# A streaming encoder step on eight cores: the gate function as one ScalarE instruction, up-projection tiles in groups, and a re-planned order

## The chip, the cores and the metric

The kernel runs as one program on the 8 cores of one Trainium2 chip. Each core has a TensorE (PE), a VectorE (DVE), a ScalarE (ACT), a GpSimd (POOL) and a SyncE (SP, which here only issues transfers), and 16 DMA engines. The metric is the device time of the slowest core, in microseconds (us). The median of three runs before the change is 2775.67 us (2774.83 to 2777.96).

## The reference, cut to what matters

One layer over a prompt of 4 x 8192 tokens and a decoding batch of 32 x 16 tokens. The layer normalises, projects, runs latent attention with 8 heads (block-causal, chunks of 64) beside a gated linear recurrence over 512 channels, joins both in an output projection, and then runs a gated feed-forward block with a convolution of width 3 over time:

```python
    o_rg = h.astype(x.dtype) * jax.nn.gelu(rg_gate)
    x = x + jnp.concatenate([o_mla, o_rg], axis=-1) @ w_out
    # gated ConvFFN
    up = rmsnorm(x, norm_ffn_g) @ w_ffn_up  # (B, T, 2*FF_DIM), FF_DIM = 2816
    upc, new_ff_buf = causal_dwconv(up, ff_buf, w_ffn_conv, b_ffn_conv)
    x = x + (jax.nn.gelu(upc[..., :FF_DIM]) * upc[..., FF_DIM:]) @ w_ffn_down
```

`jax.nn.gelu` is here its tanh form: gelu(x) = 0.5 x (1 + tanh(0.79788 (x + 0.044715 x^3))).

## The kernel before, in words

**Tiling.** A pair of cores shares one of the four prompts. Each core builds keys and values for all 16 blocks of 512 tokens (b = 0 to 15), and owns every second block: for its 8 own blocks (k = 0 to 7) it computes queries, attention over all keys so far, the output projection and the feed-forward block. The work of own block k grows with k, since its attention reads 4k+4 pairs of key tiles for each of 8 heads (1152 steps in all, one exponential of up to 128x1024 for each, L1591). Channels of the recurrence and of the feed-forward block lie on partitions, tokens in the free dimension.

**Threads and a planner.** Each engine's work is written as several threads (generators): X reads and transposes the input, K makes keys and values, Q queries, R the recurrence, S and V the two attention products, F the output projection and the feed-forward products, T, G and H the convolution and the gate, D and E the decoding batch. At build time a planner (`plan`, with the class `Stand`) simulates the five engines with a cost for each instruction. On each engine it picks, among the pieces whose inputs are ready, the one with the smallest priority; the priorities come from the dictionary `PRI` (one number for the offset or the stretch of each thread). The result is one fixed order of instructions for each engine, written out before the program runs; PSUM banks are dealt out by the same simulation. A DMA's modelled time is its bytes over `RATE`, 1.6 times as much where the innermost dimension has 128 elements.

**The feed-forward block** (22 pairs of channel tiles; pair j has the gate half, `isb` = 0, and the value half, `isb` = 1). The weight tile of 256 KB is loaded (`F_sp`), 8 matmuls of 512 columns fill one PSUM bank (L1877). ScalarE writes the first tap of the convolution and the bias from PSUM to SBUF (Identity, L1930), VectorE adds the second and third tap, reading the bank again (L1946, L1951), after which the bank is free. In own block 7 one more small instruction adds the halo that the decoding threads computed (L1957). The gate function of a pair is then: Square on ScalarE (L1966), a fused add and multiply on VectorE (L1987), Tanh on ScalarE (L1972), while GpSimd multiplies the gate half by the value half (L1979); VectorE's last fused instruction (L1999) writes the pair in bf16 into `HT`, which the down-projection (L1896) reads. The value half carries the factor 0.5 through its scaled weights. The accumulators have two buffers for each half (`ACA`, `ACB`) and the gate two more (`GF`).

**The recurrence** (thread R, 16 blocks x 4 channel tiles): projection (L1495), four convolution taps and a cast on VectorE (L1398, L1404, L1410), two gate products, Tanh, Exp and Square on ScalarE, a Sqrt over two tiles (L1317, which stands in another activation table than Exp and Tanh, so that a table load of ScalarE precedes it and the next Exp), and a scan on VectorE. Own blocks add a gate product (L1520) with the same Square, fused, Tanh, fused, fused sequence (L1325 to L1464).

**Start.** The weights of the feed-forward block are cast from f32 to bf16 through DRAM by GpSimd's queue (`W_gp`, 76 casts of 256 KB written each); cast i is held until input tile t has been squared. The end: the decoding batch (thread E) runs its up-projection beside the last attention, its down-projection beside the last feed-forward block.

## Time and profile before

| | |
|---|---|
| median of 3 runs | 2775.67 us |
| the profiled execution's own time | 2794.59 us |
| its span, slowest core (core 7) | 2793.5 us |
| spans of the 8 cores | 2752.4 to 2793.5 us |
| busy: PE, DVE, ACT, POOL | 2467.1 (88%), 1873.1 (67%), 2116.2 (76%), 725.8 us (26%) |
| mean granted clock of TensorE, core 7 | 0.954 of full |

The page's 40 slices show each engine's busy share over time, in tenths, 69.8 us a slice:

```
PE   3556777999999999999999999999999999999796
DVE  2566669877976698558765586555765556576784
ACT  2456557768876898788977999779997889987452
PEclk9789889999999999999999999999999999999998
DMA  9999955767556656574557555575555776677754
```

A busy PE includes pipeline time, so that 9 does not say that it runs at its peak. PEclk is the granted clock in tenths. DMA is the mean share of the 16 DMA engines.

### The profile page before, as it was taken

Reading aid. Unit: us, or ns where it says so; the run is one execution under the profiler, and the core shown is the slowest. Engines: PE = TensorE matmul, PEld = TensorE weight load, DVE = VectorE, ACT = ScalarE, POOL = GpSimd, SP = SyncE. Lnnn points to the kernel's source line nnn. Section 1 sums busy time; section 2 is a strip of 40 time slices with the busy share of each in tenths; the row PEclk is TensorE's granted clock in tenths of the full one; section 3 lists DMA queues with packets and bytes.
Section 4 is the critical chain, followed back from the end, with each engine's and each line's share of the span. In section 5 each row is a group of like instructions: output and inputs, shape, how many; then the busy total and the mean of one; then the engine's idle time right before and its main releaser. Section 6 shows DMA issues by size and latency. Waiting matters only on the chain.

```text
span 2793.5 us, 71257 instructions; the slowest of 8 cores (2752.4 to 2793.5 us)
## 1 busy us (share of the span) xinstructions
PE 2467.1 (88%) x22440; PEld 1526.8 (55%) x22440; DVE 1873.1 (67%) x3391; ACT 2116.2 (76%) x3140; POOL 725.8 (26%) x1363
## 2 busy tenths in 40 slices
PE   3556777999999999999999999999999999999796
PEld 2323433565456645664566645665457666657545
DVE  2566669877976698558765586555765556576784
ACT  2456557768876898788977999779997889987452
POOL 4434313422231223122222222122221122221232
PEclk9789889999999999999999999999999999999998
DMA  9999955767556656574557555575555776677754
GB/s 163 168 160 172 162 139 119 195 162 200 153 148 172 185 152 174 151 208 128 157 163 198 161 154 165 140 208 152 138 141 152 189 170 152 140 213 211 217 175 125
DMA packets 292740, 463.21 MB, mean 166 GB/s; under 512 B 47580, under 2 KB 131356, under 8 KB 291672
## 3 DMA queue, kind: packets, MB, share of 16 engines
q1 hardware_dynamic: 274376, 429.70, 56.4%
q0 software_dynamic: 18000, 28.94, 8.4%
q8 instruction: 193, 3.16, 0.5%
q14 instruction: 171, 1.40, 0.2%
HBM read 438.81 MB, written 70.13 MB: 182 GB/s over the span
## 4 chain that ended last, share of the span: by engine, by line
PE 67%; DMA 9%; ACT 7%; issue 7%; DVE 6%; POOL 3%; SPq 2%; DVEq 0%; ACTq 0%; POOLq 0%
PE PSA L1877 16%; PE PSA L1896 10%; PE PSA L1580 8%; PE PSA L1658 8%; PE PSA L1581 7%; PE PSA L1855 3%; ACT PT L1591 3%; PE PSA L1495 3%; DMA XT<-xp 3%; DMA WR<-wrgx_s 2%; PE PSA L996 2%; DMA vs_s<-VX 2%; DMA CKVB<-cckv 1%; PE PSA L1196 1%; POOL ACB L1979 1%
## 5 line engine op out<-in xcount | busy, mean ns | idle before, releaser
L1591 ACT ACTIVATE PT<-PSA 128x1024 bf16<-128x1024 f32 (+2 forms) x1152 | 1108.8, 994 | 226.6 <-PE PSA L1581 194.9
L1877 PE MATMUL PSA<-XN2T,WF 128*128 128x512 bf16 x2816 | 685.2, 386 | 19.9 <-DVE ACA L1951 6.3
L1580 PE MATMUL PSA<-QT,KX 128*128 128x512 bf16 (+1 forms) x1152 | 439.1, 381 | 100.8 <-ACT PT L1591 89.4
L1658 PEld LDWEIGHTS PSA<-VS,PT 128*128 128x128 bf16 x8832 | 401.6, 98 | 229.9 <-issue 55.8
L1658 PE MATMUL PSA<-VS,PT 128*128 128x65 bf16 x8832 | 436.4, 194 | 24.7 <-DVE PT L1600 12.4
L1979 POOL TENSOR_TENSOR ACB<-ACB,ACA 128x512 f32<-128x512 f32 x176 | 259.4, 1474 | 666.0 <-DVE ACB L1951 584.3
L1581 PE MATMUL PSA<-QT,KX 128*128 128x512 bf16 (+2 forms) x1152 | 432.1, 375 | 0.0
L1877 PEld LDWEIGHTS PSA<-XN2T,WF 128*128 128x128 bf16 x2816 | 259.1, 99 | 304.4 <-issue 72.5
L1896 PE MATMUL PSA<-WF,HT 128*128 128x256 bf16 x2816 | 352.4, 275 | 9.3 <-DVE HT L1999 7.7
L1896 PEld LDWEIGHTS PSA<-WF,HT 128*128 128x128 bf16 x2816 | 268.5, 99 | 59.4 <-issue 11.6
L1580 PEld LDWEIGHTS PSA<-QT,KX 128*128 128x128 bf16 x1152 | 113.3, 98 | 204.5 <-issue 155.9
L1930 ACT ACTIVATE ACA<-PSA,CST 128x512 f32<-128x512 f32 x176 | 137.8, 783 | 39.1 <-PE PSA L1877 27.6
L1930 ACT ACTIVATE ACB<-PSA,CST 128x512 f32<-128x512 f32 x176 | 137.5, 781 | 32.3 <-PE PSA L1877 23.6
L1404 DVE SCALAR_TENSOR_TENSOR XC<-RX,CST,XC 128x512 f32<-128x512 f32 (+1 forms) x204 | 152.3, 747 | 10.0 <-DVE XC L1404 0.5
L1946 DVE SCALAR_TENSOR_TENSOR ACA<-PSA,CST,ACA 128x511 f32<-128x511 f32 x176 | 130.8, 743 | 41.7 <-ACT ACA L1930 36.9
L1999 DVE SCALAR_TENSOR_TENSOR HT<-GF,ACB 128x512 bf16<-128x512 f32 x176 | 122.4, 696 | 49.0 <-ACT GF L1972 36.3
L1946 DVE SCALAR_TENSOR_TENSOR ACB<-PSA,CST,ACB 128x511 f32<-128x511 f32 x176 | 130.6, 742 | 33.2 <-ACT ACB L1930 32.8
L1987 DVE SCALAR_TENSOR_TENSOR GF<-GF,ACA 128x512 f32<-128x512 f32 x176 | 130.1, 739 | 24.0 <-ACT GF L1966 22.9
L1581 PEld LDWEIGHTS PSA<-QT,KX 128*128 128x128 bf16 x1152 | 113.7, 99 | 55.8 <-issue 7.0
L1972 ACT ACTIVATE GF<-GF 128x512 f32<-128x512 f32 x176 | 111.8, 635 | 36.7 <-DVE GF L1987 36.4
L1951 DVE SCALAR_TENSOR_TENSOR ACB<-PSA,CST,ACB 128x510 f32<-128x510 f32 x176 | 130.9, 744 | 7.9
L1951 DVE SCALAR_TENSOR_TENSOR ACA<-PSA,CST,ACA 128x510 f32<-128x510 f32 x176 | 130.8, 743 | 7.6
(323 smaller groups left out, 3792.1 us busy)
## 6 DMA issues: line engine op xcount, KB each, us to landing
WF<-wup_s SPq DMA_DIRECT2D x352, 256.0 KB, 3.0
WF<-wdn_s SPq DMA_DIRECT2D x160, 256.0 KB, 3.2
VS<-vs_s SPq DMA_DIRECT2D x288, 132.0 KB, 3.2
KX<-kn_s SPq DMA_DIRECT2D x288, 128.0 KB, 3.3
KX<-kr_s SPq DMA_DIRECT2D x288, 128.0 KB, 3.7
XT<-xp SPq DMA_DIRECT2D x64, 512.0 KB, 9.0
WR<-wrgx_s SPq DMA_DIRECT2D x68, 256.0 KB, 4.6
WF<-wout_s SPq DMA_DIRECT2D x64, 256.0 KB, 4.9
```

The source lines that it names most:

```text
L1404: q.e.scalar_tensor_tensor(out=x, in0=r_x(c, b)[:, :, j:j + L], scalar=w[:, j:j + 1], in1=x, op0=ALU.mult, op1=ALU.add).then_inc(*R_dve.ma ...
L1580: q.e.matmul(PSP[p][:, 0:n0], KX[i % 3][:, tt * 128:(tt + 1) * 128], QT[:, h, l0:512], start=True, stop=True)
L1581: q.e.matmul(PSP[p][:, n0:n0 + n1], KX[i % 3][:, (tt + 1) * 128:(tt + 2) * 128], QT[:, h, l1:512], start=True, stop=True).then_inc(*A_qk.m ...
L1591: q.e.activation(out=PT[m % 3][:, 0:n0 + n1], in_=PSP[banks.of("s", k, h, u)][:, 0:n0 + n1], func=AF.Exp, scale=SCALE).then_inc(*A_act.mar ...
L1658: e = q.e.matmul(PS[a][:, s * 128:s * 128 + 65], PT[m % 3][:, o + s * 128 - l:o + s * 128 - l + 128], VS[i % 3][:, 2 * u % 8 + x, 0:65], s ...
L1877: i = q.e.matmul(PS[p], WF[w % 5][:, c * 128:(c + 1) * 128], XN2T[:, c, :], start=c == 0, stop=c == 7)
L1896: i = q.e.matmul(PS[p][:, s % 2 * 256:s % 2 * 256 + 256], HT[:, j, s * 128:(s + 1) * 128], WF[w % 5][:, j % 4 * 256:j % 4 * 256 + 256], st ...
L1930: i = q.e.activation(out=t_out(k, j, isb)[:], in_=PS[p], func=AF.Identity, scale=CST[:, C_FCW + ch * 3 + 2:C_FCW + ch * 3 + 3], bias=CST[: ...
L1946: q.e.scalar_tensor_tensor(out=ac[:, 1:512], in0=PS[p][:, 0:511], scalar=CST[:, C_FCW + ch * 3 + 1:C_FCW + ch * 3 + 2], in1=ac[:, 1:512], ...
L1951: q.e.scalar_tensor_tensor(out=ac[:, 2:512], in0=PS[p][:, 0:510], scalar=CST[:, C_FCW + ch * 3:C_FCW + ch * 3 + 1], in1=ac[:, 2:512], op0= ...
L1979: q.e.tensor_tensor(out=ACB[j % 2][:], in0=ACB[j % 2][:], in1=ACA[j % 2][:], op=ALU.mult).then_inc(*G_pool.mark("ab", k, j))
L1987: q.e.scalar_tensor_tensor(out=g, in0=g, scalar=1.0 / GC1, in1=ACA[j % 2][:], op0=ALU.add, op1=ALU.mult).then_inc(*G_dve.mark("g1", k, j))
```

## The change

ScalarE's own function for the tanh form of gelu replaces Square, Tanh and the fused instructions around them, both in the feed-forward block and in the recurrence's gate. The up-projection's order is no longer pair by pair: in own blocks 0 to 6 it goes in groups of 4, 4, 4, 4, 3 and 3 pairs, first the group's gate halves, then its value halves, and ScalarE runs the Gelus of a group one behind the other; own block 7 keeps groups of one. In own blocks 1 to 6 the first tap of the value halves moves from ScalarE to VectorE. GpSimd's product of the two halves now writes `HT` itself. `ACA` has five buffers and `GF` is gone (the norm's scratch tiles lie in `ACA`). In the recurrence's first two blocks the first tap and the cast move from VectorE to ScalarE. The eight casts of the output weights are held one for each input tile in place of two. Weight DMAs are written with flat rows of 1024 elements. The decoding batch's convolution runs over all 102 columns in one instruction in place of two, its last product in three in place of one, and one GpSimd instruction applies the factor 0.5. The planner's costs, `RATE` and most of `PRI` have new values, and the planner now charges a table load by the order it has chosen. The halo instruction of own block 7 waits for the tap before it.

```diff
-PRI = dict(e=0.012, o=0.061, x=-0.100, k=0.000, q=0.000, r=0.245, r2=0.305, rf=0.234, fo=0.147, fo1=0.168,
-           fu=0.250, fu1=0.480, fd=0.750, fd1=0.240, xl=-0.093, wl=-0.099, dec=6.514, eu=7.641, eu1=0.424, ed=8.347,
-           av=0.018, al=-0.077)
+PRI = dict(rg=0.363, e=-0.029, o=0.061, x=-0.113, k=-0.009, q=0.016, r=0.143, r2=0.292, rf=0.234, fo=0.147,
+           fo1=0.069, fu=0.185, fu1=0.48, fd=0.719, fd1=0.24, xl=-0.467, wl=-0.19, dec=6.509, eu=7.641, eu1=0.423,
+           ed=8.368, av=0.018, al=-0.212)
+EARLY = 2
...
-RATE = 255e3
+RATE = 243e3
...
+    def up_order(sizes):
+        out, j0 = [], 0
+        for n_ in sizes:
+            out += [(j_, s_) for s_ in range(2) for j_ in range(j0, j0 + n_)]
+            j0 += n_
+        return out
+    GROUPS = [(4, 4, 4, 4, 3, 3)] * (NOWN - 1) + [(1,) * NPAIR]
+    UPO = [up_order(x) for x in GROUPS]
...
         for i, x in enumerate(CASTS):
-            t = 2 + i // 2 if i < 16 else 10 + (i - 16) // 4
+            t = 2 + i // 1 if i < 8 else 8 + (i - 8) // 4
...
-                q.e.dma_start(out=WR[i % 3][:], in_=wrgg_s[:, c]).then_inc(*L_wr.mark(i))
+                q.e.dma_start(out=flat(WR[i % 3][:]), in_=flat(wrgg_s[:, c])).then_inc(*L_wr.mark(i))
...
+                    if b < EARLY:
+                        if n:
+                            q.wait_ge(*R_dve.at("v0", n - 1))
+                        q.wait_ge(*R_act.at("rx", n))
+                        q.wait_ge(*R_pool.at("hi", n))
+                        q.e.activation(out=XC[:], in_=RX[:, c % 2, 0:512], func=AF.Identity,
+                                       scale=CST[:, C_RGW + c * 4:C_RGW + c * 4 + 1],
+                                       bias=CST[:, C_RGB + c:C_RGB + c + 1]).then_inc(*R_act.mark("t0", n))
+                        yield r_pri(b, c, 0.1)
+                        q.wait_ge(*R_dve.at("t", n, 3))
+                        if n:
+                            q.wait_ge(*R_pe.at("i", n - 1))
+                        q.e.copy(out=XCB[:], in_=XC[:]).then_inc(*R_act.mark("xcb", n))
+                        yield r_pri(b, c, 0.15)
...
-                        q.e.activation(out=GS[n % 2][:], in_=GS[n % 2][:], func=AF.Tanh,
-                                       scale=GC1 * GC2).then_inc(*R_act.mark("gt", n))
-                        yield r_pri(b, 2 * cp, 0.9)
+                        q.e.activation(out=GS[n % 2][:], in_=PS[banks.of("rg", n)], func=AF.Gelu_apprx_tanh
+                                       ).then_inc(*R_act.mark("gg", n))
+                yield r_pri(b, 2 * cp, 0.5)
         q.wait_ge(*R_dve.at("v0", 67))
...
-                                             op1=ALU.mult).then_inc(*R_dve.mark("g2", n))
-                    yield r_pri(b, c, 0.95)
-                    q.wait_ge(*R_dve.at("g2", n))
+                    q.wait_ge(*R_act.at("gg", n))
                     q.wait_ge(*R_dve.at("sc", n))
                     if b >= 5:
                         q.wait_ge(*F_pe.at("wf", WFI[b // 2 - 2, "o", 3, 1]))
-                    q.e.scalar_tensor_tensor(out=CATR[b // 2 % 2][:, c, :], in0=RV[:, c % 2, :], scalar=0.5, in1=g,
-                                             op0=ALU.mult, op1=ALU.mult).then_inc(*R_dve.mark("cat", n))
-                    yield r_pri(b, c, 0.95)
...
     def t_out(k, j, isb):
-        return (ACB if isb else ACA)[j % 2]
-    def t_free(q, m, isb):
...
+        m = k * NPAIR + j
+        return ACB[m % 2] if isb else ACA[m % 5]
+    def t_free(q, k, j, isb):
+        m = k * NPAIR + j - (2 if isb else 5)
+        if m >= 0:
+            q.wait_ge(*G_pool.at("h", *UPS[m]))
+        if (k, j, isb) == (0, 0, 0):
+            q.wait_ge(*D_dve.at("qth"))
+        q.wait_ge(*F_pe.at("wf", WFI[k, "u", j, isb]))
+    def on_dve(k, isb):
+        return isb == 1 and 1 <= k < NOWN - 1
     def T_scalar(q):
-        for m, (k, j) in enumerate(UPS):
-            for isb in range(2):
-                ch = j + 22 * isb
-                p = banks.of("u", k, j, isb)
-                t_free(q, m, isb)
-                if m == 0 and isb == 0:
-                    q.wait_ge(*D_dve.at("qth"))
-                q.wait_ge(*F_pe.at("wf", WFI[k, "u", j, isb]))
-                i = q.e.activation(out=t_out(k, j, isb)[:], in_=PS[p], func=AF.Identity,
-                                   scale=CST[:, C_FCW + ch * 3 + 2:C_FCW + ch * 3 + 3],
-                                   bias=CST[:, C_FCB + ch:C_FCB + ch + 1])
+        for k, j, isb in UPX:
+            ch = j + 22 * isb
+            p = banks.of("u", k, j, isb)
+            if not on_dve(k, isb):
+                t_free(q, k, j, isb)
                 if k == NOWN - 1:
                     q.wait_ge(*K_pool.at("krb", NBLK))
-                    i = q.e.copy(out=UHP[:, ch, :], in_=PS[p][:, 510:512])
-                i.then_inc(*T_act.mark("i", k, j, isb))
-                yield f_pri(k, "u", j)
+                    q.e.copy(out=UHP[:, ch, :], in_=PS[p][:, 510:512])
+                q.e.activation(out=t_out(k, j, isb)[:], in_=PS[p], func=AF.Identity,
+                               scale=CST[:, C_FCW + ch * 3 + 2:C_FCW + ch * 3 + 3],
+                               bias=CST[:, C_FCB + ch:C_FCB + ch + 1]).then_inc(*T_act.mark("i", k, j, isb))
+                yield f_pri(k, "u", j, isb)
     def T_vec(q):
-        for k, j in UPS:
-            for isb in range(2):
-                ch = j + 22 * isb
-                p = banks.of("u", k, j, isb)
-                ac = (ACB if isb else ACA)[j % 2]
+        for k, j, isb in UPX:
+            ch = j + 22 * isb
+            p = banks.of("u", k, j, isb)
+            ac = t_out(k, j, isb)
+            if on_dve(k, isb):
+                t_free(q, k, j, isb)
+                q.e.tensor_scalar(out=ac[:], in0=PS[p], scalar1=CST[:, C_FCW + ch * 3 + 2:C_FCW + ch * 3 + 3],
+                                  scalar2=CST[:, C_FCB + ch:C_FCB + ch + 1], op0=ALU.mult,
+                                  op1=ALU.add).then_inc(*T_dve.mark("c0", k, j, isb))
+                yield f_pri(k, "u", j, isb)
+                q.wait_ge(*T_dve.at("c0", k, j, isb))
+            else:
                 q.wait_ge(*T_act.at("i", k, j, isb))
-                q.e.scalar_tensor_tensor(out=ac[:, 1:512], in0=PS[p][:, 0:511],
-                                         scalar=CST[:, C_FCW + ch * 3 + 1:C_FCW + ch * 3 + 2], in1=ac[:, 1:512],
-                                         op0=ALU.mult, op1=ALU.add).then_inc(*T_dve.mark("c1", k, j, isb))
-                yield f_pri(k, "u", j)
-                q.wait_ge(*T_dve.at("c1", k, j, isb))
-                q.e.scalar_tensor_tensor(out=ac[:, 2:512], in0=PS[p][:, 0:510],
-                                         scalar=CST[:, C_FCW + ch * 3:C_FCW + ch * 3 + 1], in1=ac[:, 2:512],
-                                         op0=ALU.mult, op1=ALU.add).then_inc(*T_dve.mark("c2", k, j, isb))
-                yield f_pri(k, "u", j)
-                if k == NOWN - 1:
-                    q.wait_ge(*E_dve.at("tp", j, isb))
-                    q.e.tensor_tensor(out=ac[:, 0:2], in0=ac[:, 0:2], in1=HTP[:, ch, :],
-                                      op=ALU.add).then_inc(*T_dve.mark("c3", k, j, isb))
-                    yield f_pri(k, "u", j)
+            q.e.scalar_tensor_tensor(out=ac[:, 1:512], in0=PS[p][:, 0:511],
+                                     scalar=CST[:, C_FCW + ch * 3 + 1:C_FCW + ch * 3 + 2], in1=ac[:, 1:512],
+                                     op0=ALU.mult, op1=ALU.add).then_inc(*T_dve.mark("c1", k, j, isb))
+            yield f_pri(k, "u", j, isb)
+            q.wait_ge(*T_dve.at("c1", k, j, isb))
+            q.e.scalar_tensor_tensor(out=ac[:, 2:512], in0=PS[p][:, 0:510],
+                                     scalar=CST[:, C_FCW + ch * 3:C_FCW + ch * 3 + 1], in1=ac[:, 2:512],
+                                     op0=ALU.mult, op1=ALU.add).then_inc(*T_dve.mark("c2", k, j, isb))
+            yield f_pri(k, "u", j, isb)
+            if k == NOWN - 1:
+                q.wait_ge(*E_dve.at("tp", j, isb))
+                q.wait_ge(*T_dve.at("c2", k, j, isb))
+                q.e.tensor_tensor(out=ac[:, 0:2], in0=ac[:, 0:2], in1=HTP[:, ch, :],
+                                  op=ALU.add).then_inc(*T_dve.mark("c3", k, j, isb))
+                yield f_pri(k, "u", j, isb)
     def G_scalar(q):
-        for m, (k, j) in enumerate(UPS):
-            if m >= 2:
-                q.wait_ge(*G_dve.at("h", *UPS[m - 2]))
-            q.wait_ge(*T_dve.at("c3" if k == NOWN - 1 else "c2", k, j, 0))
-            q.e.activation(out=GF[j % 2][:], in_=ACA[j % 2][:], func=AF.Square).then_inc(*G_act.mark("sq", k, j))
-            yield f_pri(k, "u", j)
-    def H_scalar(q):
...
+        for k in range(NOWN):
+            j0 = 0
+            for n in GROUPS[k]:
+                js = range(j0, j0 + n)
+                j0 += n
+                for j in js:
+                    q.wait_ge(*T_dve.at("c3" if k == NOWN - 1 else "c2", k, j, 0))
+                for j in js:
+                    q.e.activation(out=t_out(k, j, 0)[:], in_=t_out(k, j, 0)[:],
+                                   func=AF.Gelu_apprx_tanh).then_inc(*G_act.mark("g", k, j))
+                yield f_pri(k, "u", js[-1], 0)
     def G_gp(q):
         for k, j in UPS:
-            q.wait_ge(*T_dve.at("c3" if k == NOWN - 1 else "c2", k, j, 1))
-            q.e.tensor_tensor(out=ACB[j % 2][:], in0=ACB[j % 2][:], in1=ACA[j % 2][:],
-                              op=ALU.mult).then_inc(*G_pool.mark("ab", k, j))
-            yield f_pri(k, "u", j)
-    def G_vec(q):
...
-    def H_vec(q):
...
+            if j == 0:
+                q.wait_ge(*(F_pe.at("wf", WFI[k - 1, "d", 3, 5]) if k else D_pe.at("uk", 3)))
             if j < 8:
                 q.wait_ge(*W_xm.at(k, 2 + j // 4))
                 q.wait_ge(*F_dve.at("xf", k, 2 + j // 4))
-            q.wait_ge(*G_act.at("th", k, j))
-            q.wait_ge(*G_pool.at("ab", k, j))
-            q.e.scalar_tensor_tensor(out=HT[:, j, :], in0=GF[j % 2][:], scalar=1.0, in1=ACB[j % 2][:], op0=ALU.add,
-                                     op1=ALU.mult).then_inc(*G_dve.mark("h", k, j))
-            yield f_pri(k, "u", j)
+            q.wait_ge(*G_act.at("g", k, j))
+            q.wait_ge(*T_dve.at("c3" if k == NOWN - 1 else "c2", k, j, 1))
+            q.e.tensor_tensor(out=HT[:, j, :], in0=t_out(k, j, 0)[:], in1=t_out(k, j, 1)[:],
+                              op=ALU.mult).then_inc(*G_pool.mark("h", k, j))
+            yield f_pri(k, "u", j, 1)
...
+            q.e.tensor_scalar(out=ACD[1], in0=ACD[1], scalar1=0.5, scalar2=1.0, op0=ALU.mult,
+                              op1=ALU.mult).then_inc(*E_pool.mark("hb", j))
+            q.wait_ge(*E_pool.at("hb", j))
             q.e.tensor_tensor(out=ACD[1], in0=ACD[1], in1=ACD[0], op=ALU.mult).then_inc(*E_pool.mark("ab", j))
             yield e_pri("u", j)
         s1 = STD[:ND, 3:4]
...
+                q.e.tensor_scalar(out=ACD[isb], in0=UD[isb][:, 2:104], scalar1=w[:, 2:3],
+                                  scalar2=CST[:, C_FCB + ch:C_FCB + ch + 1], op0=ALU.mult,
+                                  op1=ALU.add).then_inc(*E_dve.mark("t0", j, isb))
                 yield e_pri("u", j)
                 q.wait_ge(*E_dve.at("t0", j, isb))
-                for ac, u, L in views:
-                    i = q.e.scalar_tensor_tensor(out=ac, in0=u[:, :, 1:1 + L], scalar=w[:, 1:2], in1=ac, op0=ALU.mult,
...
+            own = [x[:, 0:72].rearrange("p (g w) -> p g w", w=18)[:, :, 0:16] for x in (GD, ACD[1])]
+            hal = [x[:, 72:102] for x in (GD, ACD[1])]
+            q.e.scalar_tensor_tensor(out=HTD[:, j, 0:64].rearrange("p (g l) -> p g l", g=4), in0=own[0], scalar=1.0,
+                                     in1=own[1], op0=ALU.add, op1=ALU.mult)
+            for t in range(2):
+                i = q.e.scalar_tensor_tensor(out=HTD[:, j, 64 + t:80:2], in0=hal[0][:, t:30:4], scalar=1.0,
+                                             in1=hal[1][:, t:30:4], op0=ALU.add, op1=ALU.mult)
+            i.then_inc(*E_dve.mark("h", j))
             yield e_pri("u", j)
...
```

## Rows read from the trace of the kernel before

**Rows 1.** Busy time by stretch, core 7: stretch, length, PE, PEld, DVE, ACT, POOL, PEclk, DMA share, GB/s.

```profile
0.00:350.00 350.00, 203.86 (x1436) 115.04 (x1436) 198.55 (x370) 170.28 (x293) 135.26 (x328) 0.86 0.97 165
350.00:490.00 140.00, 105.13 (x613) 49.30 (x614) 111.98 (x174) 93.26 (x136) 38.04 (x54) 0.87 0.54 130
490.00:2590.00 2100.00, 1998.22 (x19303) 1261.88 (x19301) 1420.92 (x2560) 1766.86 (x2521) 497.60 (x913) 0.98 0.62 168
2634.00:2740.00 106.00, 96.82 (x491) 47.95 (x492) 91.73 (x170) 61.19 (x131) 32.59 (x22) 0.97 0.57 167
```

**Rows 2.** The same view, two stretches inside own block 0's up-projection, and a late one.

```profile
430.00:460.00 30.00, 22.96 (x100) 9.31 (x97) 29.09 (x45) 20.18 (x32) 10.83 (x13) 0.94 0.39 114
460.00:490.00 30.00, 21.24 (x123) 10.17 (x123) 28.33 (x41) 20.56 (x29) 15.31 (x21) 0.87 0.74 135
...
1960.00:2030.00 70.00, 62.94 (x578) 33.91 (x576) 50.75 (x81) 69.00 (x95) 15.58 (x17) 1.00 0.50 139
```

**Rows 3.** What TensorE waited for: us in total, times, longest; stretch 490 to 2590 us.

```profile
PE PSA L1580 <- ACT PT L1591: 55.0, 79, 1.8
```

**Rows 4.** The same view, stretch 0 to 490 us.

```profile
PE PSA L683 <- DVE XNP L653: 37.9, 5, 17.1
```

**Rows 5.** Groups of instructions on VectorE and GpSimd: busy us, mean ns, idle before.

```profile
L1951 DVE SCALAR_TENSOR_TENSOR ACB<-PSA,CST,ACB 128x510 f32<-128x510 f32 x176 | 130.9, 744 | 7.9
L1987 DVE SCALAR_TENSOR_TENSOR GF<-GF,ACA 128x512 f32<-128x512 f32 x176 | 130.1, 739 | 24.0 <-ACT GF L1966 22.9 <-issue 0.3
L1999 DVE SCALAR_TENSOR_TENSOR HT<-GF,ACB 128x512 bf16<-128x512 f32 x176 | 122.4, 696 | 49.0 <-ACT GF L1972 36.3 <-POOL ACB L1979 11.8 <-issue 0.2
L1398 DVE TENSOR_SCALAR XC<-RX,CST 128x512 f32<-128x512 f32 x64 | 35.9, 561 | 37.6 <-ACT RX L1285 36.0 <-issue 0.3
...
L1979 POOL TENSOR_TENSOR ACB<-ACB,ACA 128x512 f32<-128x512 f32 x176 | 259.4, 1474 | 666.0 <-DVE ACB L1951 584.3 <-DVE ACB L1957 77.1 <-ACT CKV L757 4.3
```

**Rows 6.** Instructions of VectorE one by one, own block 7: start us, length us, instruction.

```profile
2701.15 0.68 DVE L1999 SCALAR_TENSOR_TENSOR HT<-GF,ACB 128x512 bf16<-128x512 f32 x1
...
2702.67 0.75 DVE L1951 SCALAR_TENSOR_TENSOR ACB<-PSA,CST,ACB 128x510 f32<-128x510 f32 x1
2703.33 0.15 DVE L1957 TENSOR_TENSOR ACB<-ACB,KRAW 128x2 f32<-128x2 f32 x1
...
2705.57 0.68 DVE L1999 SCALAR_TENSOR_TENSOR HT<-GF,ACB 128x512 bf16<-128x512 f32 x1
```

**Rows 7.** Own block 7: the instructions of lines 1999 and 1877, duration min/median/max, first and last start.

```profile
L1999 DVE SCALAR_TENSOR_TENSOR HT<-GF,ACB x22: 676/681/693, 2644.2 to 2746.4; 128x512 bf16<-128x512 f32 x22
...
L1877 PE MATMUL PSA<-XN2T,WF x352: 376/379/631, 2634.1 to 2728.5; 128*128 128x512 bf16 x176
```

**Rows 8.** Groups of instructions on ScalarE: busy us, mean ns, idle before.

```profile
L1930 ACT ACTIVATE ACB<-PSA,CST 128x512 f32<-128x512 f32 x176 | 137.5, 781 | 32.3 <-PE PSA L1877 23.6 <-DVE HT L1999 6.8
L1972 ACT ACTIVATE GF<-GF 128x512 f32<-128x512 f32 x176 | 111.8, 635 | 36.7 <-DVE GF L1987 36.4
...
L1966 ACT ACTIVATE GF<-ACA 128x512 f32<-128x512 f32 x176 | 111.6, 634 | 5.6 <-DVE ACA L1951 2.8 <-DVE ACA L1957 2.6
L1317 ACT ACT_TABLE_LOAD x34 | 43.6, 1283 | 5.0 <-DVE RX L1419 4.5
```

**Rows 9.** ScalarE around a Sqrt, then TensorE in the same microseconds: start, length, instruction.

```profile
1894.74 1.28 ACT L1317 ACT_TABLE_LOAD   x1
1896.04 1.15 ACT L1317 ACTIVATE RX<-RX,CON 128x1024 f32<-128x1024 f32 x1
1897.20 1.28 ACT L1591 ACT_TABLE_LOAD   x1
...
1899.67 0.38 PE L1580 MATMUL PSA<-QT,KX 128*128 128x512 bf16 x1 [1.05 <-ACT PT L1591]
```

**Rows 10.** The page's count of DMA packets, and one line of its DMA issues.

```profile
DMA packets 292740, 463.21 MB, mean 166 GB/s; under 512 B 47580, under 2 KB 131356, under 8 KB 291672
...
WR<-wrgx_s SPq DMA_DIRECT2D x68, 256.0 KB, 4.6
```

212 lines of the change are left out of this document (84 added, 128 removed).

## The prediction

> **What bounds the kernel now.** I read the busy times by stretch first, since an average over the whole says little here [rows 1]. Three regimes show. From 0 to 350 us the DMA engines are busy 97% of the time while TensorE works 203.9 of 350 us: input, casts of the weights and spills come in no faster, and TensorE is short of work. From 490 to 2590 us TensorE works 1998.2 of 2100 us: it is the bound, with 101.8 us of gaps in all, at a clock of 0.98. Between and after (350 to 490, and 2634 to 2740 us) TensorE has 34.9 and 9.2 us of gaps and VectorE is the busiest partner: in own block 0's up-projection it works 57.4 of 60 us while TensorE works 44.2 [rows 2], and in own block 7's, with no attention left beside it, its instructions stand shoulder to shoulder [rows 6]. So the question for each edit is which of TensorE's gaps it closes; TensorE's own work is not touched by any. Next I read what TensorE waited for. In the long middle the largest entry is the score product (L1580), which waits for ScalarE's exponential to free its banks: 55.0 us in 79 waits [rows 3]. In the start it is the transposed input, 37.9 us in 5 waits [rows 4], behind the input's DMA.
>
> **The gate function on VectorE.** For each of the 176 pairs two fused instructions go: 739 and 696 ns [rows 5], together 1.44 us, 253 us over the kernel. Added on VectorE are 132 first taps (22 pairs x own blocks 1 to 6). The trace has none from PSUM with two column operands: a TENSOR_SCALAR of that shape from SBUF takes 561 ns, a fused tap from PSUM 744 ns [rows 5]; I take 0.75, near the second, since the source is what they share, so 132 x 0.75 = 99 us (74 to 99 us by the two rows, and an eighth more if the second operand costs what the first row cannot show). VectorE falls from 1873 us by about 150, and more with the recurrence's gate.
>
> Where VectorE binds, that is time. Own block 7: a pair takes 2705.57 - 2701.15 = 4.42 us of VectorE now [rows 6]. The two fused instructions go, 1.3 us of it at their overlapped pace. The halo instruction gets a wait: now it starts 0.66 us after a tap of 0.75 us, before that tap has ended [rows 6]; I add 0.15 us twice for each pair. That leaves about 3.4 us a pair, 22 us less over 22 pairs, but TensorE becomes the bound before that: of 2634 to 2740 us it idles 9.2 us [rows 1], and until the last pair at 2746.4 us [rows 7] a few more, since the last up matmul starts at 2728.5 us and the down-projection then waits for the last pairs. What is late next is the tail behind the last value tile: one tap on ScalarE, two on VectorE, the halo, and now GpSimd's product, 1.47 us [rows 5], where the 0.7 us instruction stood. I take -14 us, bounds 0 and -22.
>
> Own block 0 keeps its first taps on ScalarE, so the same 1.4 us a pair goes, 31 us of VectorE between 400 and 540 us, where it is full. TensorE's gap there is 15.8 us in 430 to 490 us [rows 2], 34.9 us in the wider stretch [rows 1]. I take -14 us, bounds 0 and -31.
>
> **ScalarE in the middle.** Removed: 132 first taps x 0.781 = 103 us, and one of Square and Tanh for 176 pairs, 112 us [rows 8], if Gelu takes what Tanh takes on the same tile (635 ns; I take that, the two functions around it differ by 1 ns; bounds 0.6 and 0.8, the longest 512-column form being 0.78). The recurrence's gate loses 32 more instructions of some 0.6 us. Added: table loads. A load takes 1.283 us [rows 8]. Gelu stands apart from Exp, or the planner would not group it: 6 groups x 7 own blocks x 2 loads = 84 at most, one more for each of the 16 gate pairs behind Sqrt, two at the end: 102 x 1.283 = 131 us. In own block 7 the decoding batch's small Tanhs are over when its Gelus begin, so none are forced there. Net about -103 - 112 - 19 + 131 = -103 us, and 11 us back in the first two recurrence blocks, so -92 of 2116 us. In 1960 to 2030 us ScalarE works 69.0 of 70 us and TensorE 62.9 [rows 2]: there relief is time. TensorE's waits for it are 55.0 us in the middle [rows 3]; bounds 0 and -55. I take -25, since ScalarE's load falls by a twentieth, which does not end a wait but thins it.
>
> Against it stands what a group does to the exponentials. A group is a load, four Gelus, a load: 1.28 + 4 x 0.635 + 1.28 = 5.1 us without one. The nearest row is a Sqrt between two loads, from 1894.74 to 1898.48 us, 3.7 us; TensorE idled 1.05 us of it [rows 9]. A group falls inside the up-projection, whose matmuls need no exponential and can be put there, so I take 0.3 us for each of the 42 groups, +13 us; bounds 0 and 2.4 us (5.1 less the 2.7 us that TensorE covered in that row), +101 us. Middle net: -12 us.
>
> On the price of a load rows and rule differ. The rows show the load 1.28 us long, the Sqrt 0.02 us behind it, and the next load 0.01 us behind the Sqrt [rows 9]. The Trainium skill, page "ScalarE: Activation LUTs", section "What ACT_TABLE_LOAD costs", adds a drain of about 1.38 us to each switch, 2.66 us in all. By that, 102 switches would cost ScalarE 141 us more, and its load would rise above that of before; it speaks against this change, and is a rival below.
>
> **Edits with little in them.** Flat rows for weights: if the recurrence's weight loads moved as 256-byte rows now, 68 loads of 1024 rows would alone make 69,632 packets under 512 B; the page counts 47,580 in the whole kernel [rows 10]. So they are merged already and I price the edit at nothing; it only removes the planner's 1.6-fold charge. Fewer casts early (by tile 7, 6 are released in place of 12) and input loads planned earlier: total DMA work stays, the order improves for the input; against 37.9 us of waits [rows 4] I take -5, bounds -38 and +15 (weights that then come late for own block 0). The decoding convolution drops 132 small VectorE instructions and gets 44, GpSimd 22 more; it runs from 2463 us beside attention, where VectorE has slack: nothing. GpSimd's 176 products are as many as before, 259 us [rows 5], on an engine busy a quarter of the time, but each now stands between the taps and the down-projection; its cover is the rest of the up-projection. The rest of `PRI` has no price that the trace shows; it widens the range.
>
> **Sum.** -14 - 14 - 12 - 5 = -45 us. The profiled execution took 2794.59 us (span 2793.5), so it would become 2749.6. It lies 18.9 us above the median of the runs; taken off that median, 2775.67 - 45 = 2730.7 us.
>
> **The rivals.**
> *More than the sum.* The waits for ScalarE go wholly (-30 more) and the new plan fills part of the first 350 us (-20 more): -95, 2681 us. For it: TensorE idles 146 us in those 350 [rows 1], and banks that the recurrence's gate held for VectorE come free at ScalarE. Against it: DMA at 97%.
> *Only the end.* The other relief is hidden, because TensorE works 95% of the middle [rows 1] and thinner waits are taken up by others: -14, 2762 us.
> *No change.* The plan loses in the middle what the ends win: within 0.2%, 5.5 us, which is about what a measurement of this kernel can tell from no change.
> *Groups starve TensorE (slower).* A group stops the exponentials, the score banks stay full, and the value halves must wait for Gelu and for two buffers, so the up-projection has no free bank to fill the hole. At 2.4 us a group instead of 0.3 it is +88 on the -45: +43, 2819 us. It decides from (45 + 13) / 42 = 1.4 us a group on. For it: the idle of 1.05 us in the shorter Sqrt hole [rows 9]. Against it: the up-projection there needs only VectorE.
> *A switch costs more than its row (slower).* If each load held ScalarE 1.38 us longer, uncovered, two for each of 42 groups add 116 us: +71, 2847 us. Against it: the gap of 0.02 us [rows 9]. That is the page's rule on the drain.
> *It doesn't do what it says:* for the flat rows I hold that for sure; it costs nothing.
>
> **How the numbers follow.** Forecast 0.42, more 0.22, only the end 0.13, no change 0.05, starved 0.15, costlier switch 0.03. Faster 0.77, same 0.05, slower 0.18. Cases of both signs are there; the forecast's own range is 2708 to 2752 us (its terms each half way to a bound). For 8 in 10 I take 2672 to 2790 us: it holds the first four cases, leaves the starved ones out, and stops short of all bounds taken together.
>
> **What would show it.** Right: in own block 7 the products into `HT` at TensorE's pace, the last about 15 us earlier behind the first up matmul; VectorE near 1.65 ms and ScalarE near 2.02 ms busy; about 172 table loads of 1.28 us with nothing behind them; TensorE's waits for the exponential in the middle near 40 us; as many DMA packets under 512 B as before. Wrong: waits of 1.4 us or more at L1580 around each group of Gelus, gaps before up matmuls that wait for VectorE's value taps or GpSimd's product, a first FFN that starts later because its weights do, or first taps from PSUM of over 0.9 us.

## The result, and the profile after

The changed kernel takes 2746.29 us (median; the least is 2741.03) against 2775.67 us: the ratio is 0.9896, with a 95% interval from 0.9867 to 0.9925. That is 29 us less; 45 us less had been forecast. The profiled execution took 2743.33 us, so it stands 3 us below its median, while that of before stood 18.9 us above its own. In some executions, whatever the kernel, the four cores of one half of the chip (0 to 3, or 4 to 7) run at a lower granted clock and end later: the ratios leave such executions out, and since cores 4 to 7 did so mildly in the profile of before (2785 us at a clock of 0.954 on their mean, against 2757 us at 0.962 on cores 0 to 3), its steps are read on cores 0 to 3.

The page of the changed kernel: span, engines, DMA packets, and one line of its DMA issues.

```profile
span 2742.0 us, 69628 instructions; the slowest of 8 cores (2707.1 to 2742.0 us)
PE 2407.2 (88%) x22061; PEld 1518.1 (55%) x22440; DVE 1691.9 (62%) x3001; ACT 2056.4 (75%) x2915; POOL 709.3 (26%) x1385
...
DMA packets 292729, 463.12 MB, mean 169 GB/s; under 512 B 47580, under 2 KB 131356, under 8 KB 291672
...
WR<-wrgx_s SPq DMA_DIRECT2D x68, 256.0 KB, 4.2
```

VectorE fell from 1873 to 1692 us, ScalarE from 2116 to 2056, and the packets under 512 B are as many as in [rows 10] to the last one. (TensorE's records lack 379 of 22440 matmuls here, so its busy sum reads low: the same order of instructions with all records, in the first experiment below, has 2440.0 us.)

The stretches of [rows 1], now on core 2, in the same columns.

```profile
0.00:350.00 350.00, 171.31 (x1113) 91.59 (x1130) 162.24 (x296) 155.63 (x270) 123.34 (x300) 0.76 0.92 152
350.00:490.00 140.00, 120.20 (x816) 65.78 (x832) 108.44 (x175) 108.69 (x154) 42.28 (x73) 0.95 0.55 138
490.00:2590.00 2100.00, 1984.15 (x19303) 1277.07 (x19640) 1327.03 (x2363) 1732.90 (x2362) 504.60 (x971) 0.99 0.64 173
2590.00:2742.00 152.00, 131.58 (x833) 83.67 (x840) 94.25 (x169) 59.20 (x131) 39.08 (x42) 0.93 0.58 175
```

The first line is worse than before: TensorE works 171.3 us where it worked 203.9 (209.2 on the same core 2), at a clock of 0.76 where it was 0.86 (0.83 on core 2), and the DMA share is 0.92 where it was 0.97. Everything gained comes after 350 us. To see how much in which step, I took four moments from the traces of all 8 cores of either kernel: the first up matmul of own block 0, the last down matmul of own block 0, the last one of own block 6, and the end. Means over the cores, in us:

| | to the first up matmul | own block 0 | own blocks 1 to 6 | rest | sum |
|---|---|---|---|---|---|
| before, cores 0 to 3 | 387 | 205 | 1963 | 203 | 2757 |
| before, all cores | 391 | 205 | 1971 | 203 | 2771 |
| after, all cores | 412 | 200 | 1926 | 191 | 2728 |
| difference from before, cores 0 to 3 | +25 | -4 | -38 | -12 | -29 |
| forecast | -5 | -14 | -12 | -14 | -45 |

Against all cores of before the differences would sum to 43 us while the medians differ by 29. Against its cores 0 to 3 they sum to 29 us, as the medians do: most of the excess lies in the start and the middle, where cores 4 to 7 of before took 396 and 1979 us.

The groups that answer to [rows 5] and [rows 8]: ScalarE's table loads (first four), its Gelus, VectorE's new first tap, GpSimd's product.

```profile
L1606 ACT ACT_TABLE_LOAD x68 | 87.2, 1283 | 1.2
L1991 ACT ACT_TABLE_LOAD x43 | 55.2, 1283 | 4.3 <-DVE ACA L1971 3.2 <-DVE ACA L1978 0.4
L1353 ACT ACT_TABLE_LOAD x34 | 43.6, 1283 | 26.4 <-PE PSA L1535 21.2 <-DVE RX L1446 5.0
...
L1991 ACT ACTIVATE ACA<-ACA 128x512 f32<-128x512 f32 x176 | 98.5, 619 | 3.1 <-DVE ACA L1978 2.6
...
L1959 DVE TENSOR_SCALAR ACB<-PSA,CST 128x512 f32<-128x512 f32 x132 | 106.4, 806 | 41.3 <-PE PSA L1890 38.1
L2004 POOL TENSOR_TENSOR HT<-ACA,ACB 128x512 bf16<-128x512 f32 x176 | 227.4, 1293 | 651.3 <-DVE ACB L1971 367.3
```

With 24 loads on other lines there are 169 loads (172 forecast), each 1.283 us. A Gelu takes 619 ns (635 taken), a first tap 806 ns (750 taken), the product 1293 ns (1474 taken).

What TensorE waited for in the middle, 600 to 2500 us: total, times, longest. The first line is of the kernel before, the others of the changed one.

```profile
PE PSA L1580 <- ACT PT L1591: 52.5, 76, 1.8
...
PE PSA L1595 <- ACT PT L1606: 24.9, 49, 2.0
PE PSA L1596 <- ACT PT L1606: 7.1, 13, 1.2
PE PSA L1231 <- DVE QT L1200: 5.9, 6, 1.3
PE PSA L1890 <- DVE ACB L1971: 5.2, 10, 1.3
```

In this stretch the line of [rows 3] went from 52.5 us in 76 waits to 24.9 in 49, and 7.1 us more stand on a second line of the score product. The new wait, an up matmul behind VectorE's value taps, is 5.2 us in all.

One group of Gelus: ScalarE, then TensorE in the same microseconds (start, length, instruction).

```profile
1902.26 1.01 ACT L1606 ACTIVATE PT<-PSA 128x1024 bf16<-128x1024 f32 x1
1903.29 1.28 ACT L1991 ACT_TABLE_LOAD   x1
1904.59 2.19 ACT L1991 ACTIVATE ACA<-ACA 128x512 f32<-128x512 f32 x4
1906.80 1.28 ACT L1606 ACT_TABLE_LOAD   x1
1908.09 1.02 ACT L1606 ACTIVATE PT<-PSA 128x1024 bf16<-128x1024 f32 x1
...
1905.19 1.89 PE L1890 MATMUL PSA<-XN2T,WF 128*128 128x512 bf16 x8
1906.92 0.60 PE L1040 MATMUL PSA<-KTC,W_UKP 128*128 128x512 bf16 x2
1907.35 1.89 PE L1890 MATMUL PSA<-XN2T,WF 128*128 128x512 bf16 x8
1909.26 0.38 PE L1595 MATMUL PSA<-QT,KX 128*128 128x512 bf16 x1
```

For 4.8 us (1903.29 to 1908.09) no exponential runs, and TensorE fills the hole without a gap, with up matmuls above all. The loads have 0.01 and 0.02 us behind them; behind each of the 168 loads that another instruction of ScalarE follows in this trace it starts within 0.013 us. The drain of about 1.38 us per switch that the Trainium skill, page "ScalarE: Activation LUTs", section "What ACT_TABLE_LOAD costs", adds does not show; the trace disagrees.

Own block 7 in either role, now on core 2: durations min/median/max, first and last start.

```profile
L1890 PE MATMUL PSA<-XN2T,WF x343: 378/379/635, 2604.8 to 2688.4; 128*128 128x512 bf16 x172
...
L2004 POOL TENSOR_TENSOR HT<-ACA,ACB x22: 1262/1271/1276, 2612.2 to 2696.8; 128x512 bf16<-128x512 f32 x22
```

The last product into `HT` starts 2696.8 - 2604.8 = 92.0 us behind the first up matmul; before it was 2746.4 - 2634.1 = 112.3 [rows 7]. That is 20 us earlier. (On core 2 of before the two starts were 2712.3 and 2600.8 us, 111.5 us apart.)

### The profile page after: what moved, and what is told of

Its sections match the earlier page's. It is cut to its first block, busy times and chain, and to the rows that moved or that the text cites. A ratio compares the mean times of both kernels' runs of the same rounds, so it can differ in the third digit from the quotient of the medians.

```text
span 2742.0 us, 69628 instructions; the slowest of 8 cores (2707.1 to 2742.0 us)
## 1 busy us (share of the span) xinstructions
PE 2407.2 (88%) x22061; PEld 1518.1 (55%) x22440; DVE 1691.9 (62%) x3001; ACT 2056.4 (75%) x2915; POOL 709.3 (26%) x1385
## 2 busy tenths in 40 slices
DMA packets 292729, 463.12 MB, mean 169 GB/s; under 512 B 47580, under 2 KB 131356, under 8 KB 291672
## 4 chain that ended last, share of the span: by engine, by line
PE 67%; DMA 11%; ACT 7%; issue 7%; DVE 5%; POOL 2%; SPq 1%; DVEq 0%; ACTq 0%; POOLq 0%; another core or an unknown queue 0%
PE PSA L1890 17%; PE PSA L1909 10%; PE PSA L1596 8%; PE PSA L1673 8%; PE PSA L1595 6%; PE PSA L1869 4%; PE PSA L1510 3%; ACT PT L1606 3%; DMA XT<-xp 3%; DMA kn_s<-KP 2%; PE PSA L1535 2%; PE PSA L1013 2%; DMA TABK<-tabk 1%; PE PSA L1213 1%; PE PSA L1040 1%
## 5 line engine op out<-in xcount | busy, mean ns | idle before, releaser
L1890 PE MATMUL PSA<-XN2T,WF 128*128 128x512 bf16 x2717 | 661.3, 383 | 27.2 <-DMA WF<-wup_s 9.7
L1595 PE MATMUL PSA<-QT,KX 128*128 128x512 bf16 (+1 forms) x953 | 359.1, 377 | 71.4 <-ACT PT L1606 63.0
L2004 POOL TENSOR_TENSOR HT<-ACA,ACB 128x512 bf16<-128x512 f32 x176 | 227.4, 1293 | 651.3 <-DVE ACB L1971 367.3
L1909 PE MATMUL PSA<-WF,HT 128*128 128x256 bf16 x2816 | 345.7, 273 | 1.0 <-POOL HT L2004 0.7
L651 ACT ACTIVATE XNP<-XT 128x1024 bf16<-128x1024 f32 x64 | 67.9, 1060 | 109.3 <-DMA XT<-xp 105.4
L1959 DVE TENSOR_SCALAR ACB<-PSA,CST 128x512 f32<-128x512 f32 x132 | 106.4, 806 | 41.3 <-PE PSA L1890 38.1
L1510 PE MATMUL PSA<-XNT,WR 128*128 128x512 bf16 x427 | 111.2, 396 | 18.7 <-ACT RV L1334 16.5
L1440 DVE SCALAR_TENSOR_TENSOR RV<-RV,XC 128x512 f32<-128x512 f32 (+1 forms) x68 | 46.5, 683 | 93.4 <-ACT RV L1334 93.3
```

The source lines that it names most:

```text
L1510: i = q.e.matmul(PS[p][:, 0:N], WR[w % 3][:, k, :], xs[:, k, :], start=k == 0, stop=k == 7)
L1595: q.e.matmul(PSP[p][:, 0:n0], KX[i % 3][:, tt * 128:(tt + 1) * 128], QT[:, h, l0:512], start=True, stop=True)
L1890: i = q.e.matmul(PS[p], WF[w % 5][:, c * 128:(c + 1) * 128], XN2T[:, c, :], start=c == 0, stop=c == 7)
L1909: i = q.e.matmul(PS[p][:, s % 2 * 256:s % 2 * 256 + 256], HT[:, j, s * 128:(s + 1) * 128], WF[w % 5][:, j % 4 * 256:j % 4 * 256 + 256], st ...
L2004: q.e.tensor_tensor(out=HT[:, j, :], in0=t_out(k, j, 0)[:], in1=t_out(k, j, 1)[:], op=ALU.mult).then_inc(*G_pool.mark("h", k, j))
```

## The experiments

Every kernel ran in 5 rounds beside the kernel before; ratios below are to it, with their intervals. Each edit of the source also makes the planner write a new order, with priorities that were chosen for another kernel. Except for the flat rows, where the order was held, every price below contains that too, and no run separates it. My theory after the result: the middle gained because ScalarE lost the value taps, and could lose them only because Gelu had emptied VectorE; the start lost because ScalarE got the first two recurrence blocks' first tap and cast.

**The flat rows alone.** The weights' DMAs go back to the unflattened form, in the same order.

```
-            q.e.dma_start(out=flat(wrgx_s[:, c]), in_=flat(w_rgx_d[:, c])).then_inc(*L_rgx.mark(c))
+            q.e.dma_start(out=wrgx_s[:, c], in_=w_rgx_d[:, c]).then_inc(*L_rgx.mark(c))
```

> The changed kernel with the weight DMAs written as eight rows of 128 elements again (the rotary table's stays flat), the planner's price held so that every engine's order is instruction for instruction the changed kernel's. If the flat rows are the same transfers, the time stays at 2746 us within the runs' spread of some 8 us and the packets under 512 B stay at 47580. Rival: the rows are real; the 104 recurrence loads then come as 256-byte rows, packets under 512 B rise by some 100,000, and the first 350 us, where DMA is over 90% busy, grow by 10 us or more.

Ratio 0.9901 [0.9881, 0.9921], middle 1929 us, and again 47580 packets under 512 B. The edit moves nothing; it also serves as a second measurement of the changed kernel (first up matmul at 414 us).

**The old priorities.**

```
-PRI = dict(rg=0.363, e=-0.029, o=0.061, x=-0.113, ... xl=-0.467, wl=-0.19, dec=6.509, ...
+PRI = dict(rg=0.7, e=0.012, o=0.061, x=-0.100, ... xl=-0.093, wl=-0.099, dec=6.514, ...
```

> The changed kernel with the priorities of the kernel before (the gate product's at its former 0.7). Theory: the middle's gain (own block 0's last down matmul to own block 6's, 1983 us before and 1923 us after on core 7) comes from the removed VectorE and ScalarE work, and the start's loss (first up matmul 400 us before, 417 us after on core 7) from the new order. Then the middle stays within 15 us of 1923 us, the first up matmul comes before 400 us, and the time is 2730 to 2746 us. Rival: the new order made the middle's gain; the middle goes back to 1960 us or more and the time to 2770 us.

Ratio 0.9888 [0.9867, 0.9909]. The middle is 19 us longer (1945) and the rest 9 shorter (182); the start is as late (410), not before 400 us as I expected. In sum no gain of the new numbers can be measured, and the late start is not theirs.

**Gelu without the value taps.** All first taps of the up-projection stay on ScalarE.

```
     def on_dve(k, isb):
-        return isb == 1 and 1 <= k < NOWN - 1
+        return False
```

> The changed kernel with the value halves' first tap of own blocks 1 to 6 back on ScalarE: 132 x 0.78 = 103 us more for ScalarE, 106 us less for VectorE, neither full on average. If ScalarE is what the middle waits for, the wait of the score product for the exponential (32 us in 490 to 2540 us) rises to 50 us or more and the time by 15 to 40 us. Rival: VectorE's relief was the gain; then less VectorE work helps or changes nothing, -10 to +5 us.

Ratio 1.0079 [1.0062, 1.0095]: slower than before, 51 us above the changed kernel (more than the 40 us that I allowed), and all of it in the middle (1981 us; start, own block 0 and rest are 412, 201, 191). Its engines, and TensorE's wait for the exponential from 600 to 2500 us:

```profile
PE 2454.0 (88%) x22440; PEld 1525.2 (55%) x22440; DVE 1588.1 (57%) x2869; ACT 2141.1 (77%) x3048; POOL 704.7 (25%) x1385
...
PE PSA L1595 <- ACT PT L1606: 55.3, 70, 3.2
```

VectorE has 285 us less to do than before and the middle is 18 us longer: VectorE's relief buys nothing there by itself, while ScalarE at 2141 us is 25 us above before.

**The value taps without Gelu**, on the kernel before.

```
+                if isb and 1 <= k < NOWN - 1:
+                    t_free(q, m, isb)
...
+                    q.e.tensor_scalar(out=ac[:], in0=PS[p], scalar1=CST[:, C_FCW + ch * 3 + 2:C_FCW + ch * 3 + 3],
+                                      scalar2=CST[:, C_FCB + ch:C_FCB + ch + 1], op0=ALU.mult,
+                                      op1=ALU.add).then_inc(*T_dve.mark("c0", k, j, isb))
```

> The kernel before with one edit alone: the value halves' first tap of own blocks 1 to 6 on VectorE (132 instructions of 0.8 us), the gate function as it was. The reverse edit in the changed kernel cost 50 us. Theory: ScalarE's relief is the gain and VectorE's room, which the gate edit made, is needed for it: VectorE then has 4.4 + 0.8 us a pair in the up-projection. In the middle VectorE has 32% idle on average, so some of the gain comes without the gate edit: 10 to 30 us faster, ratio 0.989 to 0.997. Rival: VectorE was full where it counts, ratio above 1.0. Rival 2: the gate edit is worth nothing and the tap alone gives all, ratio 0.98 to 0.985.

Ratio 1.0092 [1.0068, 1.0116]: slower too, where I expected it faster. On its cores 4 to 7 the middle takes 1991 us, 28 more than before, and VectorE works 1360 us from 600 to 2500 us (core 7) where it worked 1276, ScalarE 1532 where it worked 1619:

```profile
600.00:2500.00 1900.00, 1781.97 (x17330) 1117.01 (x17328) 1359.52 (x2328) 1531.56 (x2128) 433.50 (x791) 0.99 0.60 165
```

Put beside each other: neither edit 1.000, the change without the value taps 1.0079, value taps alone 1.0092, both 0.9896. The second of these is not Gelu alone: it holds the rest of the change too, with its later start and its shorter end. The middle by itself reads 1963, 1981, 1991 and 1926 us: the value taps cost 28 us in the kernel before and win 55 in the changed one. No sum of one-at-a-time prices could give that.

**Groups of two.** 35 more groups outside own block 7, 70 more loads, 90 us more of ScalarE.

```
-    GROUPS = [(4, 4, 4, 4, 3, 3)] * (NOWN - 1) + [(1,) * NPAIR]
+    GROUPS = [(2,) * 11] * (NOWN - 1) + [(1,) * NPAIR]
```

> The changed kernel with eleven groups of two pairs in own blocks 0 to 6 in place of 4, 4, 4, 4, 3, 3: 35 groups more, up to 70 table loads of 1.28 us more (90 us of ScalarE), each hole in the exponentials 3.8 us in place of 5.1. If a hole costs TensorE what my forecast took (0.3 us), and loads cost only their length, +10 us, at most +20. Rival: a switch starves TensorE by 1.4 us or more; then +50 us or more. A third: smaller groups free banks and buffers earlier and it is faster.

Ratio 0.9991 [0.9966, 1.0016], so 0.0095 x 2776 = 26 us above the changed kernel (by the two intervals some 16 to 37), 0.76 us a group: more than my +20, less than the rival's +50. Almost the whole gain of the change hangs on the grouping. But where the 26 us arise isn't shown. The middle is 18 us shorter (1907) and the rest 43 longer (233), and the holes are as well filled as before: from the last exponential ahead of a group of Gelus to the next one behind it TensorE idles 0.2 us on the mean, over 38 holes of 5.3 us in the changed kernel and over 67 holes of 4.8 us here (means over cores 1, 3, 5, 7, 500 to 2500 us).

**More switches on the kernel before.** 42 Sqrts of one column, in the up-projections of own blocks 0 to 6 where the groups of Gelus would be; their result is not read. That is 84 loads and about 117 us of ScalarE.

```
+            if k < NOWN - 1 and j in (3, 7, 11, 15, 18, 21):
+                q.e.activation(out=SCR[:], in_=CON[:, 0:1], func=AF.Sqrt)
```

> The kernel before with 42 one-column Sqrts on ScalarE, one behind the Square of every third or fourth pair of own blocks 0 to 6, read by nobody: 84 table loads more, 1.28 us each, and 42 short instructions, 117 us of ScalarE; nothing else changes but the planned order. From the groups of two (35 groups more, 26 us slower) I expect 0.76 us for each pair of loads: +32 us, ratio 1.011. If a switch holds ScalarE 1.38 us longer than its load, the trace shows that gap behind the loads and the ratio is above 1.04. If holes of this length are covered, below 1.005.

Ratio 1.0414 [1.0379, 1.045], +113 us; the middle is 2068 us (+105). I had expected +32. Its engines; ScalarE around one of the Sqrts; TensorE's wait for the exponential from 490 to 2660 us.

```profile
PE 2486.8 (86%) x22440; PEld 1528.8 (53%) x22440; DVE 1876.4 (65%) x3391; ACT 2223.3 (77%) x3264; POOL 724.2 (25%) x1363
...
1309.70 0.63 ACT L1967 ACTIVATE GF<-ACA 128x512 f32<-128x512 f32 x1
1310.35 1.28 ACT L1969 ACT_TABLE_LOAD   x1
1311.64 0.20 ACT L1969 ACTIVATE SCR<-CON 128x1 f32<-128x1 f32 x1
1311.85 1.28 ACT L1296 ACT_TABLE_LOAD   x1
1313.14 0.69 ACT L1296 ACTIVATE RA<-PSA,CON 128x512 f32<-128x512 f32 x1
...
PE PSA L1581 <- ACT PT L1592: 116.9, 124, 3.4
```

I had set a ratio over 1.04 as the sign of a drain. The ratio came out over it, and the trace refutes the drain all the same: 0.01 us lie behind each load. ScalarE's busy time rose by 107 us and the time by 113: here ScalarE's work is exposed, about 1 us for 1 us. The limit I had set could not tell these two apart; the trace could. From 600 to 2500 us ScalarE works 1619 us before, 1631 here, 1632 without the value taps and 1640 with groups of two, each on the slowest core: 85 or 86% in four kernels whose times differ by up to 117 us. That fits an engine which, as it is queued, can't be filled further. The slope is not one everywhere, though: the groups of two raised ScalarE's busy time by 81 us (2137 for 2056) and cost 26.

**The start: the casts' release.**

```
-            t = 2 + i // 1 if i < 8 else 8 + (i - 8) // 4
+            t = 2 + i // 2 if i < 16 else 10 + (i - 16) // 4
```

> The changed kernel with the casts released as before (two for each input tile up to tile 9, then four). In the changed kernel the first up matmul comes 21 us later than before on the mean of the cores (412 for 391 us), with the former priorities as well (410). Theory: the later casts let input tiles 9 to 13 come in a burst (103 to 159 us, core 2), which releases 24 casts and the 2 MB residual loads at 111 to 135 us, just when block 1's key stores leave; those then take 36 us and the next table 34 us. Then the first up matmul comes back to 390 to 400 us and the time falls by 10 to 20 us, ratio 0.982 to 0.987. Rival: the start is late through the first two recurrence blocks' taps on ScalarE or the planner's new costs; then it stays at 412 us and the time where it is.

Ratio 0.9888 [0.9849, 0.9926]; first up matmul at 404 us (412). The theory asked for 390 to 400 us and a ratio of 0.987 or less: the start moved by less, and the time not measurably.

**The start: the first two recurrence blocks' first taps and casts on VectorE.**

```
-EARLY = 2
+EARLY = 0
```

> The changed kernel with the first tap and the cast of the recurrence's first two blocks back on VectorE. Theory (the casts' release sets the start): no change, ratio 0.987 to 0.992, first up matmul at 405 to 415 us. Rival: ScalarE in the start delays the copies of values (TensorE waited 26 us once for one) and the start is 20 us earlier, ratio 0.982 to 0.985.

Ratio 0.9863 [0.9836, 0.9889]; first up matmul at 395 us, little else moved (own block 0 204, middle 1929, rest 190). Of the 25 us lost in the start this edit alone gives back 17. The theory of the casts is out as the whole cause; the time itself falls by 9 us, which the two intervals don't separate from nothing.

**Both, and from there the size of the groups and of the tap's share.** The first kernel joins the two edits; the others start from it.

> The changed kernel with both edits of the start undone: casts released as before, and the recurrence's first two blocks' taps and cast on VectorE. Each alone moved the first up matmul by 8 and 17 us (404 and 395 us, against 412, and 391 in the kernel before). Theory: they add up, it comes at 385 to 395 us, everything behind it stays, and the ratio is 0.980 to 0.985. Rival: they are one and the same hole; then it stays at 395 us and the ratio at 0.986.

Ratio 0.9845 [0.9804, 0.9885], first up matmul at 399 us: the two don't add, as the rival had it, but this is the least ratio but one of the study, 2733 us on a before of 2775.67.

```
+    GROUPS = [(5, 5, 4, 4, 4)] * (NOWN - 1) + [(1,) * NPAIR]
```

> As the run with both edits of the start undone, with groups of 5, 5, 4, 4, 4 in place of 4, 4, 4, 4, 3, 3: 7 groups and up to 14 loads fewer, but a hole of 5.7 us in the exponentials, and all five buffers of the gate half held at once. If the loads' total length counts (26 us for 35 groups), 5 us faster than that run; rival: the longer hole and the full set of buffers cost more, and it is slower by 5 us or more.

Ratio 0.9843 [0.981, 0.9876]: no difference from groups of four and three, though 5 us either way could not be seen in intervals this wide.

```
-    def on_dve(k, isb):
-        return isb == 1 and 1 <= k < NOWN - 1
+    def on_dve(k, j, isb):
+        return (isb == 1 or j % 2 == 1) and 1 <= k < NOWN - 1
```

> As the run with both edits of the start undone, with the gate half's first tap of every second pair of own blocks 1 to 6 on VectorE too: 66 x 0.78 = 51 us less for ScalarE, 53 us more for VectorE. Theory: in the middle a microsecond of ScalarE is worth half to one of the kernel's time (103 us cost 50 us, 117 us cost 113 us) as long as VectorE has room; a pair then takes 4.2 us of VectorE in an up-projection for 3.5 us of TensorE, beside attention. So 5 to 25 us faster than that run. Rival: VectorE is already as full as it may be, as it was in the kernel before; slower by 5 us or more.

Ratio 0.9894 [0.9862, 0.9925]: some 14 us slower than its start kernel, not faster; the intervals overlap, but the middle is longer on every core (1942 to 1955 us, against 1922 to 1932). The last kernel has `(isb == 1 or True)` there, so that all first taps of own blocks 1 to 6 are on VectorE.

> As the run before this, for all pairs: 103 us less for ScalarE than in the run with both edits of the start undone, 106 us more for VectorE, 4.6 us of it a pair. If VectorE's room ends between the two, this is slower than the run with half of them, by 10 us or more, though ScalarE has less to do; if ScalarE alone decides, it is faster again by 5 to 25 us.

Ratio 1.006 [1.0039, 1.0081], 46 us above the run with half of them. Engines, and TensorE's waits from 600 to 2500 us. The start kernel of these:

```profile
PE 2430.8 (89%) x22440; PEld 1518.8 (56%) x22440; DVE 1698.9 (62%) x3017; ACT 2048.1 (75%) x2899; POOL 707.3 (26%) x1385
...
PE PSA L1597 <- ACT PT L1608: 28.0, 53, 2.0
```

Half of the gate's first taps on VectorE:

```profile
PE 2436.9 (89%) x22440; PEld 1516.1 (55%) x22440; DVE 1741.4 (63%) x3083; ACT 2005.4 (73%) x2834; POOL 702.4 (26%) x1385
...
PE PSA L1597 <- ACT PT L1608: 40.1, 69, 1.6
```

All of them:

```profile
PE 2447.2 (88%) x22440; PEld 1520.1 (55%) x22440; DVE 1792.1 (64%) x3149; ACT 1967.7 (71%) x2768; POOL 704.2 (25%) x1385
...
PE PSA L1597 <- ACT PT L1608: 60.5, 79, 2.7
PE PSA L1892 <- DVE ACB L1973: 9.5, 9, 2.2
```

ScalarE falls by 43 and by 80 us, and the middle grows from 1926 to 1947 and 1985 us. TensorE waits longest for the exponential where ScalarE is least busy. So the total of ScalarE doesn't decide alone. One would think of a queue held up on VectorE that reaches the exponentials behind the Gelus on ScalarE, but the recorded waits don't show it: from 600 to 2500 us ScalarE waits for VectorE's gate taps ahead of a Gelu's table load for 3.2, 0.5 and 4.1 us in the three kernels, and for the score products 175.0, 252.2 and 309.0 us. TensorE waits longer for the exponentials and ScalarE longer for the scores, each for the other. What sets this, the order that the planner wrote or VectorE's load (1204, 1230 and 1262 us of these 1900), stays open.

## Why the prediction held, and where it did not

The forecast was 2731.0 us; the time is 2746.3, inside the forecast's own range, and the direction was right. But the four terms are not right one by one: two sizes and one sign missed, and partly cancelled. The start missed by 30 us one way and the middle by 26 the other, so that the sum came near is in part luck. So is the range: it was said to have each term half way to a bound, and that adds up to 2680 to 2811 us, not to 2708 to 2752.

**The end, -14: right.** The rest behind own block 6 lost 12 us, and the products into `HT` come 20 us earlier (15 were forecast) at TensorE's pace. GpSimd's product measured 1.29 us, not 1.47, and the down-projection starts right behind it. All variants of the changed kernel keep that gain (182 to 197 us against 203), the one with groups of two excepted, where the rest grows and the middle shrinks.

**Own block 0, -14: too large.** It is 4 us shorter. In 350 to 490 us TensorE's busy time rose from 105.1 to 120.2 us, but the block begins 25 us later, so that stretch holds other work than in [rows 2]. Over the whole block on core 2 VectorE works 143.6 us where it worked 176.6, and TensorE 184.5 of 206 us where it worked 183.0 of 203: the relief came and bought no time. A part went to a wait that the kernel before hardly had (0.7 us on core 7), up matmuls behind the load of their weights:

```profile
PE PSA L1890 <- DMA WF<-wup_s: 9.7, 3, 4.5
```

That is a sign which the prediction had named, weights that come late. It is not the whole: cores 1 and 5 have no such wait and take 193 us, but core 0 takes 202 us with 1.7 us of it.

**The middle, -12: right in sign, mis-sized by some 26 us.** It came out at -38. The term that was mis-sized is ScalarE's relief, -25. I took half of the 55.0 us [rows 3] for all edits together; without the value taps the middle is 1981 us, with them 1926, so these alone are worth 55 us, for 103 us of instructions less on ScalarE (85 us by its busy time). That is a slope of one half to two thirds, and the exposed loads on the kernel before gave one near one (105 us in the middle for 107 us). I had taken about a quarter (25 for 92). The recorded waits understate the gain: they fell by 20 us (52.5 to 24.9 and 7.1), the middle by 38. Holes: 0.3 us a group was forecast, and 0.2 us is what TensorE idles in one on the mean. The 0.76 us a group by which groups of two are slower is not in the holes; where it is stays open. It is under the 1.4 us from which the groups would have made the change slower.

**The start, -5: the step that failed.** It came out at +25, beyond the bound of +15. I priced there only the casts' order and the input loads, held that "the order improves for the input", and counted the first taps of the first two recurrence blocks as 11 us on ScalarE's total, with no place on a path. TensorE's longest waits from 0 to 420 us, in the changed kernel, core 2:

```profile
PE PSA L700 <- DVE XNP L670: 38.3, 4, 17.1
PE PSA L1595 <- ACT PT L1606: 34.5, 17, 14.9
PE PSA L1231 <- ACT VX L790: 26.0, 1, 26.0
PE PSA L1510 <- ACT RV L1334: 16.5, 1, 16.5
...
PE PSA L1520 <- ACT XCB L1321: 6.4, 3, 3.2
```

The first line is [rows 4] unchanged. The third and fourth are single waits of 26.0 and 16.5 us for an eviction and an activation that ScalarE came to late. What ScalarE did at the time of the first of them, and its own waits from 0 to 420 us (the line of L634 is of the kernel before, on core 2 too):

```profile
131.72 0.62 ACT L790 CAST VX<-PSA 128x256 bf16<-128x256 f32 x2
159.23 1.06 ACT L651 ACTIVATE XNP<-XT 128x1024 bf16<-128x1024 f32 x1 [26.89 <-DMA XT<-xp]
...
160.29 0.35 ACT L790 CAST VX<-PSA 128x256 bf16<-128x256 f32 x1
...
ACT XNP L651 <- DMA XT<-xp: 105.4, 12, 26.9
ACT XCB L1321 <- DVE XC L1431: 4.1, 4, 2.2
...
ACT XNP L634 <- DMA XT<-xp: 53.8, 9, 14.1
```

The eviction that TensorE needed (L790) was queued behind the square of an input tile (L651) that had not landed. The waits of 16.5 us and of 14.9 us end the same way, behind ScalarE's waits of 19.8 and 15.5 us for an input tile. Over the 8 cores ScalarE stands 95 us on the mean before input squares up to 420 us, where it stood 57 us. So the step of the prediction that failed is the input's order: it did not improve, it got worse, and the wait sits at the head of ScalarE's queue. One might blame the round trip of the new cast, for which ScalarE waits until VectorE's last tap is done, but the trace gives that 4.1 us (3 us on the mean of the cores).

Why moving the taps and the cast back takes 17 of the 25 us away all the same is open: in that run ScalarE's wait for input falls to 70 us on the mean, but with the casts' release moved back too it is 92 us at nearly the same start. The casts' release alone takes 8, both together 13; some 12 us stay open. No run undoes the planner's new `RATE` and costs, by which it decides when a tile will have landed; that rival is untested. The prediction asked of an added wait what is queued behind it, but only for VectorE's halo; for ScalarE's input squares it did not ask.

**The rivals.** "Only the end" and "no change" are out, since the middle moved. "Groups starve TensorE" is out at 0.76 us a group. The dearer switch is out: 0.01 us behind the loads here and behind those of the added Sqrts. "More than the sum" would have the middle at -42, near the -38 measured, but its start at -25 came out at +25. The flat rows do nothing, as held. **Busy times** came out higher than forecast: VectorE 1692 us for 1650 (7 us of it is the first tap at 806 ns), ScalarE 2056 for 2020.

## What to carry to other kernels

Where two engines both stand at 65 to 85% beside a full TensorE, price edits in pairs: the one that empties an engine is worth what the other then moves there, and here each without the other made the middle longer (by 18 and 28 us), both together shorter by 38. Measure the slope (time per us of the engine's work) from an experiment that adds work, since the recorded waits understate it, and in the kernel that is to be changed: it was 1.1 for loads added before, 0.6 for the value taps and 0.3 for loads added by smaller groups. And for each instruction that may wait for a transfer, ask who is queued behind it on its engine: squares of input tiles that had not landed held up an eviction here for 26 us.

## What the runs showed of the hardware

- With ScalarE at 84% of the middle stretch [rows 1] of the kernel before, 107 us of table loads and short Sqrts more cost 113 us of time, though TensorE's recorded idle time there is under 5%. In the changed kernel 81 us of loads more cost 26 us.
- A switch of ScalarE's tables costs its load of 1.283 us and 0.01 to 0.02 us on either side of it, for Gelu and Sqrt alike.
- A first tap from PSUM with two column operands takes VectorE 806 ns for 128x512, against 561 ns from SBUF [rows 5]; GpSimd's product of two such tiles takes 1293 ns into bf16 and took 1474 ns into f32 [rows 5].
